# One layer of a hybrid decoder: the first norm's tiles 13 to 16 transposed by DMA instead of on TensorE

**Trace summary.** The page is one execution under the profiler, slowest core; times in us unless marked ns, Lnnn a source line. Parts: engine busy times, 40 slices in busy tenths (PEclk is TensorE's granted clock), DMA queues, the critical chain, the costliest instruction groups (busy, mean ns, idle before and its releaser), DMA issues.

```text
span 804.3 us, 13631 instructions; the slowest of 8 cores (799.2 to 804.3 us)
## 1 busy us (share of the span) xinstructions
PE 775.3 (96%) x4776; PEld 413.0 (51%) x4776; DVE 359.9 (45%) x575; ACT 296.1 (37%) x570; POOL 185.5 (23%) x232
## 2 busy tenths in 40 slices
PE   3999999899999999999999999999999999999996
PEld 2886455444444444555555555555555544444444
DVE  4687667798888877422222222222222222222223
ACT  3587224455334444335343433434334111111111
POOL 5015115666774654200101001000000000000000
PEclk9999999999999999999999999999999999999999
DMA  8875958367778774173443524422130013333311
GB/s 182 189 234 127 187 90 135 87 184 181 206 176 147 183 155 121 61 184 58 82 77 57 102 54 81 77 34 46 27 53 1 19 64 112 124 105 114 122 53 66
DMA packets 61554, 87.56 MB, mean 109 GB/s; under 512 B 40032, under 2 KB 41824, under 8 KB 60720
## 3 DMA queue, kind: packets, MB, share of 16 engines
q1 hardware_dynamic: 52864, 58.76, 26.2%
q0 software_dynamic: 8400, 27.79, 20.7%
q10 hardware_dynamic: 224, 0.15, 0.1%
HBM read 85.70 MB, written 19.60 MB: 131 GB/s over the span
## 4 chain that ended last, share of the span: by engine, by line
PE 84%; DVE 5%; DMA 4%; issue 3%; ACT 1%; POOL 1%; SPq 1%; DVEq 0%; POOLq 0%; ACTq 0%
PE pb L1118 20%; PE pb L1124 20%; PE pb L1163 19%; PE pb L848 8%; PE pb L857 8%; PE pb L971 5%; DMA sb_ht<-sb_wd 3%; PE pb L840 1%; DMA sb_X<-xp 1%; DVE sb_wd L1401 1%; PE pb L1174 1%; PE pb L960 1%; SPq L529 1%; DVE sb_ht L1480 1%; DVE sb_ht L1477 1%
## 5 line engine op out<-in xcount | busy, mean ns | idle before, releaser
L1626 DVE TENSOR_TENSOR sb_ht<-pb,sb_sgate 128x422 bf16<-128x422 f32 (+1 forms) x110 | 65.9, 599 | 247.3 <-PE pb L1124 237.7
L1118 PE MATMUL pb<-sb_xt,sb_gu 128*128 128x422 bf16 (+1 forms) x880 | 175.6, 342 | 0.0
L1124 PE MATMUL pb<-sb_xt,sb_gu 128*128 128x422 bf16 (+1 forms) x880 | 175.5, 342 | 0.0
L1163 PE MATMUL pb<-sb_wd,sb_ht 128*128 128x512 bf16 x704 | 152.1, 379 | 0.0
L1337 ACT ACTIVATE sb_sgate<-pb 128x422 f32<-128x422 f32 (+1 forms) x110 | 57.6, 524 | 180.3 <-PE pb L1118 179.4
L1124 PEld LDWEIGHTS pb<-sb_xt,sb_gu 128*128 128x128 bf16 x880 | 85.5, 97 | 72.1 <-issue 0.2
L1118 PEld LDWEIGHTS pb<-sb_xt,sb_gu 128*128 128x128 bf16 x880 | 85.3, 97 | 71.9
L857 PE MATMUL pb<-sb_ht,sb_xt 128*128 128x512 bf16 (+1 forms) x528 | 120.4, 379 | 0.7 <-DVE sb_X L1538 0.5
L1163 PEld LDWEIGHTS pb<-sb_wd,sb_ht 128*128 128x128 bf16 x704 | 68.9, 98 | 83.0
L848 PE MATMUL pb<-sb_xt,sb_wd 128*128 128x512 bf16 (+3 forms) x672 | 91.6, 296 | 2.1 <-DVE sb_xt L1391 2.1
L857 PEld LDWEIGHTS pb<-sb_ht,sb_xt 128*128 128x128 bf16 (+1 forms) x528 | 50.1, 98 | 56.3 <-issue 1.3
(11 more groups left out here) (139 smaller groups left out, 653.8 us busy)
## 6 DMA issues: line engine op xcount, KB each, us to landing
sb_X<-xp SPq DMA_DIRECT2D x32, 512.0 KB, 4.6
yp<-sb_X SPq DMA_DIRECT2D x32, 512.0 KB, 2.7
sb_gu<-gub POOLq DMA_DIRECT2D x22, 512.0 KB, 5.8
sb_X<-yp SPq DMA_DIRECT2D x16, 512.0 KB, 3.7
sb_wd<-wdb POOLq DMA_DIRECT2D x11, 512.0 KB, 7.8
sb_ht<-wretb POOLq DMA_DIRECT2D x4, 1024.0 KB, 23.6
sb_wd<-cwb POOLq DMA_DIRECT2D x12, 256.0 KB, 9.0
sb_wd<-srT SPq DMA_DIRECT2D x8, 256.0 KB, 2.8
```

The lines of the kernel that those rows point to most:

```text
L1118: ins = e.matmul(PB[bg][:, :c1 - c0], lhsT=GU[:, f % 3, kc, 0:128], rhs=XT[:, kc, c0:c1], start=(kc == 0), stop=(kc == 7))
L1124: ins = e.matmul(PB[bu][:, :c1 - c0], lhsT=GU[:, f % 3, kc, 128:256], rhs=XT[:, kc, c0:c1], start=(kc == 0), stop=(kc == 7))
L1163: ins = e.matmul(PB[bk][:n, :], lhsT=HT[:, f, mcol(t):mcol(t) + n], rhs=WD[:, f, cb * 512:(cb + 1) * 512], start=(f == 0), stop=(f == NFF ...
L1626: e.tensor_tensor(out=HT[:, f, c0:c1], in0=PB[gu_banks(k)[1]][:, :c1 - c0], in1=sgate[:, k % 2, :c1 - c0], op=ALU.mult).then_inc(S["dve_ht ...
```

**Timings so far.**

| | us |
|---|---|
| measured, median of 3 runs (range) | 807.22 (804.85 to 813.51) |
| the profiled execution's own time | 806.17 |
| its span, slowest of 8 cores | 804.3 (799.2 to 804.3) |
| TensorE busy | 775.3 (96%) |
| VectorE busy | 359.9 (45%) |
| ScalarE busy | 296.1 (37%) |
| GpSimd busy | 185.5 (23%) |
| chain of waits: TensorE | 84% |
| VectorE, one columns1 of 128 rows | 1.22 |
| DMA transposes into XT from xs, issue to landing (median of 9) | 3.8 |
| the two loads of sample states issued after WRET, to landing | 30.9 and 32.6 |

**Task.**

```python
def _layer(x, pos, conv_buf, ret_state, log_gamma, norm1_g, w_in, w_conv, ret_norm_g, w_out,
           norm2_g, w_gate, w_up, w_down):
    xn = _rmsnorm(x, norm1_g)                       # the change acts on how xn is laid out
    z = xn @ w_in                                   # 1024 -> 3*512 (convolution) + 4*512 (retention)
    b_gate, c_gate, h, q, k, v, g = jnp.split(z, cuts, axis=-1)
    u = c_gate * h
    ext = jnp.concatenate([conv_buf, u], axis=1)
    conv_out = b_gate * sum(w_conv[j] * ext[:, j:j + L] for j in range(3))
    qh, kh, vh = ...                                # rope on q and k
    o, S_new = _retention(qh, kh, vh, ret_state, log_gamma)
    ret_out = silu(g) * groupnorm(o) * ret_norm_g
    x = x + jnp.concatenate([conv_out, ret_out], axis=-1) @ w_out
    xn = _rmsnorm(x, norm2_g)
    x = x + (jax.nn.silu(xn @ w_gate) * (xn @ w_up)) @ w_down
    return x, new_conv_buf, S_new
```

**Patch.** Tiles 13 to 16 are no longer transposed on TensorE. Once ScalarE has scaled their rows, the SP queue issues a DMA transpose from xs straight into XT, and VectorE later multiplies XT in place by the norm's weights (columns1_weights, items 16 to 19). The rows of these tiles take turns in three buffers (xs1_row) instead of two. ScalarE waits for the transpose of tile t-3 before it writes its buffer again. The samples' tile stays on TensorE and moves from after item 18 to after item 19.

```diff
--- before.py
+++ after.py
@@ -59,7 +59,20 @@
 NCAR = len(CARRIED)
 NC_EARLY = 5
 FRONT = {4: 5, 5: 6, 7: 7, 8: 8, 9: 9, 10: 10, 11: 11, 12: 12, 13: 13, 14: 14, 15: 15, 16: 16, 17: 17}
-BACK = {k + 1: t for k, t in FRONT.items()}
+N1_DMA = 13
+BACK = {k + 1: t for k, t in FRONT.items() if t < N1_DMA}
+BACK[19] = SAMPLE
+LATE = {16: 13, 17: 14, 18: 15, 19: 16}
+
+
+def xs1_row(t):
+
+    return t % 2 if t < N1_DMA else (1, 0, 2)[(t - N1_DMA) % 3]
+
+
+def t1_turns(t, r):
+
+    return sum(1 for b in range(N1_DMA, min(t, SAMPLE - 1) + 1) if xs1_row(b) == r)
 
 FCH = [(MCOLS * i // 5, MCOLS * (i + 1) // 5) for i in range(5)]
 GUI = [(f, c) for f in (0, 1) for c in range(4)] + [(0, 4), (1, 4)] + [(f, c) for f in range(2, NFF) for c in range(5)]
@@ -189,7 +202,7 @@
     "d_idf", "d_tabs", "d_par", "d_csi", "d_cs", "d_xm", "d_x0", "d_x1", "d_x2", "d_x3",
     "d_cw0b", "d_cw0c", "d_cw0h", "d_cw1b", "d_cw1c", "d_cw1h", "d_cw2b", "d_cw2c", "d_cw2h", "d_cw3b", "d_cw3c", "d_cw3h",
     "d_wret", "d_wout", "d_wog", "d_s0bf", "d_s00", "d_s01",
-    "d_qk0", "d_qk1", "d_t20", "d_t21", "d_t22", "d_mx0", "d_mx1", "d_gu0", "d_gu1", "d_gu2", "d_wd", "d_gf",
+    "d_qk0", "d_qk1", "d_t10", "d_t11", "d_t12", "d_t20", "d_t21", "d_t22", "d_mx0", "d_mx1", "d_gu0", "d_gu1", "d_gu2", "d_wd", "d_gf",
     "o_x0", "o_x1", "o_x2", "o_x3", "o_y0", "o_y1", "o_y2", "o_y3", "d_xz", "d_gz", "d_pairs", "o_z0", "o_z1", "o_nrs0", "o_nrs1", "o_nc", "o_nrp",
 )
 
@@ -453,6 +466,15 @@
         def xs_row(j):
             return xs3 if j % 3 == 2 else xs[:, j % 3, :]
 
+        def xs1(t):
+            return xs3 if xs1_row(t) == 2 else xs[:, xs1_row(t), :]
+
+        def columns1_landed(w, t):
+
+            for r in range(3):
+                if t1_turns(t, r):
+                    w.wait_ge("d_t1%d" % r, 16 * t1_turns(t, r))
+
         def columns2_landed(w, j):
 
             for r in range(3):
@@ -508,6 +530,15 @@
                 w.wait_ge("dve_xa1", j)
                 e.dma_start(out=y_rows(t), in_=X[:rows(t), (L_RES + j - 1) % 4, 0:D]).then_inc(
                     S["o_x%d" % ((L_RES + j - 1) % 4)], 16)
+
+            def columns1(t):
+
+                n = rows(t)
+                w.wait_ge("act_xs1", t - NC_EARLY + 1)
+                if t1_turns(t, xs1_row(t)) > 1:
+                    w.wait_ge("d_t1%d" % xs1_row(t), 16 * (t1_turns(t, xs1_row(t)) - 1))
+                e.dma_start_transpose(out=XT[:, :, xcol(t):xcol(t) + n], in_=xs1(t)[:n, 0:D]).then_inc(
+                    S["d_t1%d" % xs1_row(t)], 16)
 
             def columns2(j):
 
@@ -559,10 +590,13 @@
                     e.dma_start(out=tabs[:, :], in_=tabs_d).then_inc(S["d_tabs"], 16)
                     e.dma_start(out=cs_t[:, :, :, :].rearrange("p t k d -> p (t k d)"), in_=cs_d).then_inc(S["d_cs"], 16)
 
+            columns1(13)
             for j in range(1, 5):
                 L = L_RES + j - 1
                 w.wait_ge("act_xs1", (L - 4) - NC_EARLY + 1)
                 load_x(L, x_rows(ORDER[j]), rows(ORDER[j]))
+                if L - 4 < SAMPLE:
+                    columns1(L - 4)
             w.wait_ge("pool_car", NCAR)
             e.dma_start(out=ncT, in_=cso[:, :, :].rearrange("p c n -> p (c n)")).then_inc(S["o_nc"], 16)
             load_s0(0)
@@ -834,10 +868,10 @@
                     w.wait_ge("dve_xs1", t + 1)
                 else:
                     w.wait_ge("act_xs1", t - NC_EARLY + 1)
-                w.wait_ge("dve_xt1", t - 1)
+                w.wait_ge("dve_xt1", min(t, N1_DMA) - 1)
                 pv = pbf(6 + t % 2).rearrange("p (k n) -> p k n", k=8)
                 for kc in range(8):
-                    ins = e.transpose(out=pv[:, kc, :n], in_=xs[:n, t % 2, kc * 128:(kc + 1) * 128],
+                    ins = e.transpose(out=pv[:, kc, :n], in_=xs1(t)[:n, kc * 128:(kc + 1) * 128],
                                       identity=ident[:n, :n])
                 ins.then_inc(S["pe_tr1"], 1)
 
@@ -1197,8 +1231,10 @@
                 if t < NC_EARLY:
                     out = MIXT[:n, t, 0:D + 1]
                 else:
-                    w.wait_ge("pe_tr1", t - 1)
-                    out = xs[:n, t % 2, 0:D + 1]
+                    w.wait_ge("pe_tr1", min(t - 1, N1_DMA))
+                    if t >= N1_DMA + 3:
+                        columns1_landed(w, t - 3)
+                    out = xs1(t)[:n, 0:D + 1]
                 e.activation(out=out, in_=x_row(t), func=AF.Square,
                              accum_out=stat[:n, t, 0:1]).then_inc(S["act_sq1"], 1)
 
@@ -1227,14 +1263,15 @@
                     n = rows(t)
                     w.wait_ge("pool_r1", t + 1)
                     w.wait_ge("act_sq1", t + 1)
-                    e.activation(out=xs[:n, t % 2, 0:D], in_=X[:n, t % 4, 0:D], func=AF.Copy,
+                    e.activation(out=xs1(t)[:n, 0:D], in_=X[:n, t % 4, 0:D], func=AF.Copy,
                                  scale=stat[:n, t, 1:2]).then_inc(S["act_xs1"], 1)
 
             def square2(j):
                 t = ORDER[j]
                 n = rows(t)
                 w.wait_ge("dve_xa1", j)
-                w.wait_ge("pe_tr1", 18)
+                w.wait_ge("pe_tr1", N1_DMA + 1)
+                columns1_landed(w, SAMPLE)
                 columns2_landed(w, j - 3)
                 e.activation(out=xs_row(j)[:n, 0:D + 1], in_=X[:n, (L_RES + j - 1) % 4, :], func=AF.Square,
                              accum_out=stat[:n, t, 2:3]).then_inc(S["act_sq2"], 1)
@@ -1386,11 +1423,19 @@
 
             def columns1(t):
                 n = rows(t)
-                w.wait_ge("pe_tr1", t + 1)
+                w.wait_ge("pe_tr1", t + 1 if t < N1_DMA else N1_DMA + 1)
                 w.wait_ge("dve_par", 1)
                 e.tensor_tensor(out=XT[:, :, xcol(t):xcol(t) + n],
                                 in0=pbf(6 + t % 2).rearrange("p (k n) -> p k n", k=8)[:, :, :n],
                                 in1=g1.unsqueeze(2).to_broadcast([128, 8, n]), op=ALU.mult).then_inc(S["dve_xt1"], 1)
+
+            def columns1_weights(t):
+
+                n = rows(t)
+                columns1_landed(w, t)
+                xt = XT[:, :, xcol(t):xcol(t) + n]
+                e.tensor_tensor(out=xt, in0=xt, in1=g1.unsqueeze(2).to_broadcast([128, 8, n]), op=ALU.mult).then_inc(
+                    S["dve_xt1"], 1)
 
             def rope(i, r, bank):
                 t = pos_of(ORDER[i])
@@ -1466,6 +1511,8 @@
                                     op=ALU.mult).then_inc(S["dve_u"], 1)
                 if k == 0:
                     columns1(4)
+                if k in LATE:
+                    columns1_weights(LATE[k])
                 if k in BACK:
                     columns1(BACK[k])
```

**Forecast.** TensorE was taken to bound the convolution stage: 17 us lost waiting for tile 16's DMA transpose, 1.8 us saved, so 807.2 + 15 = 822 us, range 805 to 833; slower by over 1% had chance 0.63.

**After the run.** New time over old: 1.0277, so slower.

| | before | after |
|---|---|---|
| median, us | 806.05 (804.85 to 813.51, 4 runs) | 828.4 (827.63 to 830.22, 4 runs) |
| ratio, with its 95% interval | | 1.0277 (1.0245 to 1.0309) |
| span of the slowest core, us | 804.3 (core 2) | 825.8 (core 5) |
| mean granted clock, by core | 0.996 to 0.999 | 0.983 to 0.985 |

The changed kernel is 22 us slower.

What follows compares the result with a forecast made beforehand.

Steps and rivals of the forecast that it cites:

- TensorE as the bound, 1.8 us removed: Convolution stage: TensorE bounds the kernel; four tiles' transposes of 0.44 us each leave its path, 1.8 us in all.
- Tiles 13 to 15 in time: Their transposes, ready before the weights are requested at 72.49 us, should land in time at 3.8 us each.
- The short end of the range: Strongest opposite case: load and weights do not hold up tile 16's transpose; it lands within 13 us, kernel 805.4 us.
- the first mechanism: Tile 16's transpose waits behind a 512 KB load of rows, landing at 94 us earliest; TensorE waits at least 7 us.
- the second: Tile 16's some 70 small packets per engine alternate with large ones until q0 empties near 112 us; wait 24 us.
- 17 us lost: TensorE's wait at item 20 for tile 16, taken between 7 and 24 us.
- the lean to the long side: Choice of 17 us for the wait at item 20, a middle between 7 and 24 us leaning to the longer.
- nothing later gives it back: After the convolution's wait, TensorE is busy to the end, so the loss stays in the kernel's time.

**Why the prediction was right, and which term of its sum was short.**

**The main cause.** The kernel became 22.4 us slower (828.4 against 806.05 us, ratio 1.0277) because the DMA transpose of tile 16 shares the DMA engines with 4 MB of retention weights and 1 MB of sample states, packet for packet. It is issued at 75.99 us, 2 us behind the weights, and lands at 110.8 us, 34.8 us later. Item 20 of the convolution, the first product that reads tile 16, is due near 88.6 us and waits for it: 23.7 us on the slowest core. With tile 16 alone put back on TensorE the kernel took 808.63 us against 807.8 for the kernel before beside it, no measurable difference. With the weights and states requested only after the transpose had landed, the transpose took 4.6 to 5.0 us and TensorE waited 0.3 to 0.5 us for it.

**TensorE as the bound, 1.8 us removed: the gaps are gone, but the gain is never seen in a time.** The prediction took four gaps of 0.44 us, in which TensorE transposes a tile between two items, off the path. In the changed kernel products follow each other on core 5 from 62.19 to 88.24 us without one of them. The gain is swallowed by the wait. Where the wait was taken away, with tile 16 back on TensorE and three tiles off it, the 1.3 us that should be left are not seen either: five cores waited 0.5 to 1.3 us for the retention weights.

**Tiles 13 to 15 in time: right.** Their transposes were issued at 65.4 to 71.8 us, ahead of the weights' request at 74.13. Their multiplies did not wait, and the run with only these three on DMA had no wait on them.

**The short end of the range, a transpose stuck behind a load of rows and landing near 94 us: not what happens.** The prediction had two bounds: the transpose waits for the slow load of rows ahead of it and then lands at once (a wait of at least 7 us), or it takes turns with large packets until the GpSimd queue is empty, near 112 us (24 us). The load did land near 90 us, 14.9 us after its issue, but the transpose behind it needed another 20 us. With the transposes issued ahead of those loads tile 16's still took 33.2 us to land, TensorE waited 20.8 to 22.6 us instead of 21.4 to 24.4, and the kernel took 830.26 us, 22.5 above the kernel before beside it. So the first mechanism adds 1 us or so and the second is nearly the whole: it landed at 110.8 and the wait was 23.7. One part of the second is off: the GpSimd queue was not empty then, it still moved 292 packets between 111 and 115 us; the transpose was through with its own turns.

**The term that was mis-sized.** The sum took 17 us lost, between its two bounds, where the turns alone give 24; with those it would have come to 807.2 - 1.8 + 24 = 829.4 us. Neither mechanism gives 822 us: that it lies near the measured time is owed to the lean to the long side, and the range reached from no loss at all to the full wait. And it left out the slow restart: after 24 us without work TensorE's granted clock stood at 0.50, and the first eight matmuls took 1.7 us more than at the full clock. With both, -1.8 + 23.7 + 1.7 = 23.6 us. On core 5 the first projection indeed starts 23.5 us later than in the kernel before (132.69 against 109.20 us), and the span is 22.5 us longer (825.8 against 803.3). The prediction's "nothing later gives it back" is off by that 1 us. Of TensorE's waits in the retention stage, the one for the DMA transposes of the mixed rows is shorter, 1.3 us instead of 2.9; that this is the 1 us is not shown. The forecast of 822 us is 6.4 below the measured 828.4, which is inside the range of 805 to 833.

**What shows turns and not a share of bytes.** Turns here are one packet of the SP queue, which carries the transpose, for one of GpSimd's, which carries the weights and the sample states. Between 92 and 96 us the SP queue moved 100 packets and GpSimd's 97, at 4.4% and 95.2% of the engines' time. With the weights' bytes unchanged but their packets about a quarter of the size, the two queues still stood at 352 and 355 packets, a packet of the weights took 0.17 us instead of 0.63, the transpose took 21.8 to 28.5 us to land instead of 32.1 to 35.5, and TensorE's wait fell from 21.4 to 24.4 us to 11.0 to 17.4. A transpose of 128 x 1024 is many small packets: the four add 57088 - 52864 = 4224 packets to the SP queue, 1056 each, 66 per DMA engine. So it needs 66 turns, and each waits for a packet of the other queue. How long they are depends on those packets. On the slowest core of the changed kernel the SP queue moved 343 packets against 344 in the 15 us from 89 to 104, beside packets of 7.4 KB in the mean, mostly weights, and 426 against 424 in the next 4 us, beside packets of 1.2 KB in the mean, mostly sample states. That is also why an earlier start gained so little: it saves turns that are short at the end. The Trainium skill, DMA: Bandwidth & Descriptors, section Queues, rings and completion order, states this round robin between the queues of a DMA engine; the traces agree with it, with the packets as the profile counts them.

**What stays open.** In the run with small packets, four of eight cores landed their transpose 5 us or so later than the other four; on one of them the load of rows in front got 29 packets against 180 for 4 us. What held it up there is not known. Nor is it known why, in the changed kernel, the SP queue moved nothing from 78 to 81 us on the slowest core, with a load and the transpose issued by 75.99.

**What to carry to other kernels.**

A DMA transpose has a price in packets, not in bytes: before moving one off TensorE, look for what another queue has in flight between its issue and its first reader, and count one of that queue's packets for each of its own (here 66 turns, of some 0.63 us beside the weights and far less beside the sample states, 32 to 36 us in all, against 5 us with the other queue empty). Here the tile whose rows were ready only as the large prefetch began was the one to leave on TensorE; the prefetch itself may have no room to move either, as here, where requesting the weights 7.7 us later cost 4.0 to 7.1 us at their first use. When several loads are issued together, the deadline is met by the last landing (30 us), not by the median one (22 us) that the list of issues prints.

**What the runs showed of the hardware that was not expected.**

- With the transpose in flight beside the weights, the two queues' packets matched to within some 3% over 4 us (97 and 100, 88 and 88, 355 and 352), though a packet of the weights took over 20 times as long as one of the transpose in the first two cases, and over 5 times in the third. The load of rows ahead of it got such turns too, once it moved: 96 packets against 95 between 83 and 88 us of the changed kernel, and 64 against 68 between 80 and 84 us of the kernel before.
- The start of the SP queue beside the weights is not so even. On core 5 of the changed kernel it moved no packet from 78 to 81 us, against 44 of GpSimd's. On the four cores where it moved none between 78 and 80 us, the issue of the transpose took 2.7 to 3.0 us and TensorE waited 23.3 to 24.4 us; on the other four 1.3 to 1.5 and 21.4 to 22.7 us. In the run with small packets it moved 29 against 180 between 80 and 84 us of core 1. The cause is open.
- A load of rows that stands behind the transpose in the SP queue is held up with it: 28.4 us to landing in the changed kernel, 35.3 us where the transposes went ahead of the loads, and 14.6 and 16.7 us for such loads beside the weights in the kernel before.
- After waits of 23.7 and 6.6 us TensorE's granted clock was at 0.50 both times, and the first 16 matmuls after the shorter one took 6.46 us, where they take 3.62 after a wait of 0.5 us.
